# A two-layer encoder trunk: 64 pair sums in the expert routing, the second expert pass's first buffers set apart, weights of the last projections loaded early

### What is the reference?

```python
def peer_ffn(xn, wq, keys, u, v):            # per block of tokens
    q = (xb @ wq).reshape(PEER_BLOCK, PEER_HEADS, 2, PEER_HALF)
    s = jnp.einsum('thsc,hskc->thsk', q, keys)
    top_s, top_i = lax.top_k(s, PEER_TOPK)
    cand = top_s[:, :, 0, :, None] + top_s[:, :, 1, None, :]
    best_s, best_c = lax.top_k(cand.reshape(PEER_BLOCK, PEER_HEADS, PEER_TOPK * PEER_TOPK), PEER_TOPK)
    i1 = jnp.take_along_axis(top_i[:, :, 0], best_c // PEER_TOPK, axis=-1)
    i2 = jnp.take_along_axis(top_i[:, :, 1], best_c % PEER_TOPK, axis=-1)
    e = (i1 * N_KEYS + i2)
    gate = jax.nn.softmax(best_s, axis=-1)
    hid = jnp.einsum('td,tkd->tk', xb, jnp.take(u, e, axis=0))
    wgt = gate * jax.nn.gelu(hid)
    return jnp.einsum('tk,tkd->td', wgt, jnp.take(v, e, axis=0))
...
    bonus = jnp.sum(rh * kh * r_k, axis=-1, keepdims=True) * vh      # rwkv7_mixer
    o = (o + bonus.reshape(B, T, W)) * g
...
    h = h + (p[i] @ ple_w[i]) * jax.nn.sigmoid(rms_norm(h, norm3_g[i]) @ ple_gate[i])   # _trunk
```

### Which lines change?

The routing adds only 64 of the 256 pairs of scores (those whose ranks can be among the best 16), in four rectangles, scans these, and decodes the position with a table of row starts and a mask. The first tile's gates and gelus of the second pass get buffers of their own, its products too, and its loads, its high and low parts come earlier in the orders of SyncE, ScalarE and VectorE. The last block's eight gate stores move from ScalarE to SyncE, ahead of those loads. The reload of constants moves behind four tiles. The first two tiles of weights of the last projections and their input p are loaded at the end of the second pass, p at the end of the memory. The bonus term of the mixing is computed in steps of bonus and gate with a release after each.

```diff
@@ -64,10 +64,14 @@
 for _name, _n in [("ident", P), ("ones", P), ("heads", P), ("iota", P), ("causal", P), ("eye", C),
-                  ("level", LEVELS * C), ("reset", MW), ("fold", DEC)]:
+                  ("level", LEVELS * C), ("reset", MW), ("fold", DEC), ("starts", TOPK)]:
     CN[_name] = _at
...
+CANDS = [(0, 1, 16), (1, 3, 8), (4, 4, 4), (8, 8, 1)]
+STARTS = [0, 16, 24, 32, 40, 44, 48, 52, *range(56, 64)]
+NCAND = 64
@@ -139,6 +143,7 @@
     c[:, CN["reset"]:CN["reset"] + MW] = r[None]
+    c[:, CN["starts"]:CN["starts"] + TOPK] = np.array(STARTS)[None]
     c[:, CN["fold"]:CN["fold"] + DEC] = i[:, None] % DEC == np.arange(DEC)[None]
@@ -304,12 +309,14 @@
         ug = [take(D) for _ in range(NUG)]
+        route_at = aligned(top[0])
         tv = take(QH * TOPK).rearrange("p (q k) -> p q k", q=QH)
...
         bf = take(2 * PH * TOPK).rearrange("p (w q k) -> p w q k", w=2, q=PH)
+        assert aligned(top[0]) - route_at >= 2 * DT
         gsum = take(PH)
@@ -340,16 +347,16 @@
         acc_g = take(D, e_top + 9 * D)
-        gs = [take(DT, A0 + i * DT) for i in range(NV)]
-        gf = [take(DT, A0 + (NV + i) * DT) for i in range(NV)]
+        gs = [take(DT, A0 + i * DT if i else s2_at + D) for i in range(NV)]
+        gf = [take(DT, A0 + (NV + i) * DT if i else s2_at + D + DT) for i in range(NV)]
         wth = [take(DT, A0 + (2 * NV + i) * DT, F32R) for i in range(NV)]
...
         assert 4 * NV * DT <= 2 * KD * DT
-        wf = [take(DT, ge_at + i * DT) for i in range(2)]
+        wf = [take(DT, route_at + i * DT) for i in range(2)]
         acc_d = take(D, s2_at)
+        pT = take(2 * T, words // 8 * 8 - 2 * T).rearrange("p (k t) -> p k t", k=2)
         top[0] = A0
-        pT = take(2 * T).rearrange("p (k t) -> p k t", k=2)
         sg = [take(T) for _ in range(2)]
@@ -546,18 +553,21 @@
+                sp_.wait_ge(gmat_out, (L + 1) * NB * GB)
+                for q in range(8):
+                    sp_.dma_start(gate_d[:, 16 * q:16 * q + 16, (NB - 1) * BLK:DT], stage[:, 16 * q:16 * q + 16, :]).then_inc(gate_saved[q // 2], 16)
...
                     if n < 2:
-                        sp_.wait_ge(ul_ready, (L + 1) * 2 * NK)
+                        sp_.wait_ge(ul_ready, (L + 1) * 2 * NK - 2 + 2 * n)
                     elif n < NV:
-                        for q in range(4):
-                            sp_.wait_ge(gate_saved[q], (L + 1) * 32 * NB)
+                        sp_.wait_ge(gate_saved[0], (L + 1) * 32 * NB)
                     else:
...
                 def load_w(n):
-                    if n == 0:
+                    if n == 1:
                         sp_.wait_ge(half_done, (L + 1) * 2 * NK)
@@ -566,24 +576,32 @@
+                load_w(0)
                 load_v(0)
                 load_v(1)
-                if L + 1 < DEPTH:
-                    back = slice(CN["eye"], CN["eye"] + D)
-                    sp_.dma_start(cn[:, back], const[:, back]).then_inc(const_in, 16)
                 for n in range(NK):
-                    load_w(n)
+                    if n > 0:
+                        load_w(n)
                     if n + 2 < NK:
                         load_v(n + 2)
+                    if n == NV and L + 1 < DEPTH:
+                        back = slice(CN["eye"], CN["eye"] + D)
+                        sp_.dma_start(cn[:, back], const[:, back]).then_inc(const_in, 16)
+                def ple_tile(n):
+                    return wple[L].rearrange("(k p) n -> p k n", p=P)[:, :, bass.ds(n * P, P)]
+                for n in range(2):
+                    weight(L, PLE_0, n, n, ple_tile(n), WK)
+                sp_.dma_start(pT, p[L]).then_inc(p_in, 16)
                 sp_.wait_ge(h_ready, L + 1)
-                sp_.dma_start(pT, p[L]).then_inc(p_in, 16)
                 if L + 1 < DEPTH:
...
                     sp_.dma_start(sm, small[L + 1]).then_inc(small_in, 16)
-                with sp_.Fori(0, PLE_T // 2) as g:
+                with sp_.Fori(1, PLE_T // 2) as g:
                     for j in range(2):
-                        weight(L, PLE_0, g * 2 + j, j, wple[L].rearrange("(k p) n -> p k n", p=P)[:, :, bass.ds((g * 2 + j) * P, P)], WK)
+                        weight(L, PLE_0, g * 2 + j, j, ple_tile(g * 2 + j), WK)
             for k in range(0, KD, 2):
@@ -746,11 +764,15 @@
-                def bonus_gate(m):
+                def bonus(m):
                     pe.wait_ge(bonus_in, L * NT + m + 1)
                     if m > 0:
-                        pe.wait_ge(bonus_read, L * NT + m)
-                    wide(6, hones, TB[4][:, m, :])
+                        pe.wait_ge(bonus_read, 2 * (L * NT + m) - 1)
+                    wide(6, hones, TB[4][:, m, :]).then_inc(wide_done, 1)
+                def gate(m):
+                    if m > 0:
+                        pe.wait_ge(bonus_read, 2 * (L * NT + m))
                     wide(4, mw[:, 4, m * P:(m + 1) * P], zs[:, 13, :]).then_inc(wide_done, 1)
@@ -860,31 +882,37 @@
                     else:
-                        bonus_gate(0)
+                        bonus(0)
+                        gate(0)
                     if new:
...
                     else:
-                        bonus_gate(1)
+                        bonus(1)
                     if new:
...
                         level_x(p - 1, 5)
+                    else:
+                        gate(1)
                     if new:
...
                     else:
-                        bonus_gate(2)
+                        bonus(2)
                     if new:
...
                         step(p - 1)
+                    else:
+                        gate(2)
                     if new:
...
                     if not old:
-                        bonus_gate(3)
+                        bonus(3)
+                        gate(3)
@@ -1390,8 +1418,6 @@
                             gates(b, 4 * hot + 2 * (m % 2) + 1)
-                        elif pair >= PART:
-                            save_gates(NB - 1, 2 + m - 2 * PART)
                         if m == 0:
@@ -1408,17 +1434,12 @@
                         save_gates(b - 1, i)
-                    elif pair == PART - 1:
-                        save_gates(NB - 1, 0)
-                        save_gates(NB - 1, 1)
-                save_gates(NB - 1, 6)
-                save_gates(NB - 1, 7)
...
                     if n < 2:
-                        act.wait_ge(half_done, (L + 1) * 2 * NK)
+                        act.wait_ge(half_done, (L + 1) * 2 * NK - 2 + 2 * n)
                     elif n >= NV:
@@ -1428,13 +1449,13 @@
                 high_v(0)
+                act.wait_ge(half_done, (L + 1) * 2 * NK)
+                high_w(0)
                 act.wait_ge(row_used, L * 2 * DOTS + DOTS)
...
                 av(hid_d, hid_d, ACT.Gelu_apprx_tanh).then_inc(hid_gelu, 1)
-                for n in range(1, NV - 1):
-                    high_v(n)
-                    high_w(n - 1)
-                for n in range(NV - 1, NK):
+                high_v(1)
+                for n in range(2, NK):
                     high_v(n)
@@ -1672,8 +1693,8 @@
                 def bonus_gate(m):
-                    dve.wait_ge(wide_done, wide_of(L, f"bonus_g{m}"))
-                    tt(cut(TB[4][:, m, :], MH), halves(6, MH), cut(v_[:, m, :], MH), ALU.mult)
+                    dve.wait_ge(wide_done, wide_of(L, f"bonus{m}"))
+                    tt(cut(TB[4][:, m, :], MH), halves(6, MH), cut(v_[:, m, :], MH), ALU.mult).then_inc(bonus_read, 1)
                     dve.wait_ge(g_out, L * NT + m + 1)
@@ -1794,12 +1815,13 @@
                         masked(p)
+                    if not old:
+                        bonus_gate(2)
                     if p + 1 < NCHUNK:
...
                     if not old:
-                        bonus_gate(2)
                         bonus_gate(3)
@@ -1859,15 +1881,15 @@
                     def pair_of(q):
-                        return s2[:, q * 256:(q + 1) * 256]
+                        return s2[:, q * NCAND:(q + 1) * NCAND]
...
                         b3 = bf[:, w, 0:heads, :].rearrange("p q k -> p (q k)").unsqueeze(2).to_broadcast([P, picks, TOPK])
-                        i3 = iota[:, 0:TOPK].unsqueeze(1).to_broadcast([P, picks, TOPK])
-                        tt(eq3, b3, i3, ALU.is_equal)
-                        dve.drain()
-                        tfs = tf[:, 0:n].rearrange("p (q w) k -> p q w k", w=2)
-                        tt(eq, eq, tfs[:, :, w, :].unsqueeze(2).to_broadcast(shape), ALU.mult)
+                        i3 = (iota[:, 0:TOPK] if w else const_of("starts", TOPK)).unsqueeze(1).to_broadcast([P, picks, TOPK])
+                        tt(eq3, b3, i3, ALU.is_equal if w else ALU.is_ge)
+                        dve.drain()
+                        tfs = tf[:, 0:n].rearrange("p (q w) k -> p q w k", w=2)[:, :, 1, :] if w else ba[:, 0, 0:heads]
+                        tt(eq, eq, tfs.unsqueeze(2).to_broadcast(shape), ALU.mult)
                         dve.drain()
```

(50 more changed lines are left out.)

### What did one profiled run look like?

The page is one execution under the profiler, slowest core; times in us unless marked ns, Lnnn a source line. Parts: engine busy times, 40 slices in busy tenths (PEclk is TensorE's granted clock), DMA queues, the critical chain, the costliest instruction groups (busy, mean ns, idle before and its releaser), DMA issues.

```text
span 3963.7 us, 65204 instructions
## 1 busy us (share of the span) xinstructions
PE 3637.4 (92%) x24642; PEld 3264.2 (82%) x24642; DVE 2935.8 (74%) x6122; ACT 1667.0 (42%) x3091; POOL 926.2 (23%) x742
## 2 busy tenths in 40 slices
PE   8889998898989799999898899988989897999998
PEld 8867897898989688888797778988989896888877
DVE  5765329999898588888367643299998996988873
ACT  4322223393948433333233222234939393333331
POOL 3200131232323233333032002212323242333320
PEclk9998999999999899999999989989999998999999
DMA  3200235789897999998221002456898989999971
GB/s 120 59 2 5 60 119 172 248 271 338 267 334 265 340 387 380 378 382 311 78 80 49 2 5 69 134 183 237 283 327 277 324 285 355 394 382 379 377 262 63
DMA packets 544662, 890.18 MB, mean 225 GB/s; under 512 B 37824, under 2 KB 361952, under 8 KB 543584
## 3 DMA queue, kind: packets, MB, share of 16 engines
q1 hardware_dynamic: 311872, 444.98, 31.8%
q0 software_dynamic: 92416, 336.17, 24.2%
q10 hardware_dynamic: 140064, 104.88, 8.1%
HBM read 778.20 MB, written 107.67 MB: 223 GB/s over the span
## 4 chain that ended last, share of the span: by engine, by line
PE 70%; DVE 18%; DMA 4%; ACT 3%; issue 2%; ACTq 2%; DVEq 1%; POOL 1%; SPq 0%
PE ps L1026 27%; PE ps L673 10%; PE ps L950 7%; PE ps L657 7%; PE ps L987 4%; PE ps L953 4%; DVE m L1954 3%; DMA expert_inputs<-m 3%; DVE m L1965 2%; PE ps L649 1%; PE ps L792 1%; PE ps L680 1%; PE ps L802 1%; PE ps L805 1%; DVE m L1870 1%
## 5 line engine op out<-in xcount | busy, mean ns | idle before, releaser
L1026 PE MATMUL ps<-m,m 128*128 128x512 f32 x4608 | 1070.7, 395 | 45.6 <-DVE m L2026 45.6
L1026 PEld LDWEIGHTS ps<-m,m 128*128 128x128 f32 x4608 | 869.5, 189 | 246.6 <-issue 44.0
L950 PE MATMUL ps<-m,m 128*128 128x384 f32 x4096 | 841.2, 348 | 2.1 <-ACT m L1321 2.0
L950 PEld LDWEIGHTS ps<-m,m 128*128 128x128 f32 x4096 | 735.3, 195 | 4.6 <-ACT m L1321 4.1
L634 POOL DMA_INDIRECT m<-in_u,m x320 | 353.9, 1106 | 1093.0 <-DVE m L1965 898.0
L953 PE MATMUL ps<-m,m 128*128 128x384 f32 x2048 | 463.5, 349 | 121.4 <-DVE m L1954 121.3
L1424 ACT ACTIVATE m<-m 128x1024 fp32r<-128x1024 f32 x256 | 271.4, 1060 | 667.8 <-PE ps L1026 631.1
L634 POOL DMA_INDIRECT m<-in_v,m x320 | 361.4, 1129 | 777.4 <-DVE ps L2038 551.6
L953 PEld LDWEIGHTS ps<-m,m 128*128 128x128 f32 x2048 | 374.7, 196 | 140.9 <-DVE m L1954 140.8
L673 PE MATMUL ps<-m,m 128*128 128x272 f32 x3648 | 467.0, 289 | 7.8 <-ACT m L1092 4.6
L673 PEld LDWEIGHTS ps<-m,m 128*128 128x128 f32 x3648 | 461.2, 189 | 11.7 <-issue 5.4
(11 more groups left out here) (264 smaller groups left out, 3980.2 us busy)
## 6 DMA issues: line engine op xcount, KB each, us to landing
m<-in_ut SPq DMA_DIRECT2D x512, 256.0 KB, 5.1
m<-in_v SPq DMA_DIRECT2D x256, 512.0 KB, 6.4
expert_inputs<-m ACTq DMA_DIRECT2D x256, 192.0 KB, 4.5
gate_matrix<-m ACTq DMA_DIRECT2D x48, 1024.0 KB, 10.0
m<-gate_matrix SPq DMA_DIRECT2D x256, 192.0 KB, 5.3
m<-expert_inputs SPq DMA_DIRECT2D x256, 192.0 KB, 7.6
m<-in_w_in SPq DMA_DIRECT2D x44, 512.0 KB, 3.8
m<-in_wq SPq DMA_DIRECT2D x32, 512.0 KB, 3.8
```

The source lines that it names most:

```text
L950: mm(ps[:, j, 0:DT], uh[j][:, k, :], x_[:, k, :], start=(k == 0 and x_ is xh), stop=False)
L1026: last = mm(ps[:, 2 * t + a, :], lhs[s][:, t * BLK:(t + 1) * BLK], rhs[s][:, a * 512:(a + 1) * 512], start=(n + w == 0), stop=(n == NK - 1 ...
```

### What were the times without the change?

| what | value |
|---|---|
| median of 3 runs | 3962.35 us (3959.05 to 3964.64) |
| profiled execution, its own time | 3965.49 us |
| its span | 3963.7 us |
| granted clock of TensorE, mean | 0.961 |
| busy: TensorE, VectorE, ScalarE, GpSimd | 92%, 74%, 42%, 23% |
| chain that ended last, by engine | PE 70%, DVE 18%, DMA 4%, ACT 3% |
| TensorE's matmuls of the first pass in layer 0 end, those of the second begin | 1323.9 us, 1343.9 us |
| second wait there, before the second tile | 3.3 us |
| one store of `gate_matrix` | 1024 KB, 10.0 us from issue to landing |

### Faster or slower?

Change in run time: -1.2%.

| what | before | changed |
|---|---|---|
| median of 4 runs each | 3963.49 us (3959.05 to 3971.33) | 3924.16 us (3915.34 to 3927.38) |
| ratio to before, 95% interval | | 0.988 (0.9862 to 0.9899) |
| profiled execution, its own time | 3965.49 us | 3925.24 us |
| its span | 3963.7 us | 3923.4 us |

The kernel became 39 us faster by the medians and 40 us by the profiled executions; 73 us were forecast, and the time lies 10 us above the range. The ratio of the record is not the quotient of the two medians, which is 0.990; by it the gain is 48 us (40 to 55). For this change the text goes by the medians and the profiled executions. These are TensorE's waits in the changed kernel (waiting line, releaser, total us, times, longest). L981 and L978 are the low and high products of the first pass, L1054 the products of the second.

The account below looks back on a forecast made before the run. TensorE was taken as busy 92% of the span, so the gain had to come out of its waits: 36 + 16 + 18 + 3 = 73 us, giving 3889 us, range 3866 to 3914.

Parts of the forecast that it names:

- The routing: First expert pass, both layers: 64 pair sums shorten VectorE's work and so TensorE's wait for low parts of u; 36 us.
- The early weights: Last projections: weights loaded into slots idle through the second pass remove nearly all of TensorE's 18.1 us wait; 18 us.
- 7 us and three times 3.5 us: Routing saving per layer: some 7 us in the first route, VectorE-limited throughout, and 3.5 us in each of three later ones.
- The passage between the passes: Start of second pass: separate first-tile buffers win 4 to 5 us, a second wait of 3.3 us goes; 16 us together.
- The finer bonus steps: Mixing: the same VectorE work reordered into finer steps, against 12.1 us of TensorE waits put down to the bonus; 3 us.

### Why was the prediction wrong?

The main cause of the gain is the routing with 64 pair sums: alone it made the kernel before 37 us faster (ratio 0.9906). The early weights and input of the last projections are worth some 22 us more; that figure comes from the stretches behind the second pass, and no run isolates it. The main causes of the shortfall are two: TensorE's wait between the first and the second expert pass, which grew where it was forecast to shrink, and the mixing, which became longer.

**The routing, forecast 36 us: right in size, half wrong in kind.** (The forecast's own parts, 7 us and three times 3.5 us in each of two layers, add up to 35.) VectorE's scans at 64 columns take 207 to 219 ns (estimated 210), the four rectangles of pair sums 1.1 us in place of 2.3, and the decoding costs about 1.9 us more. The first passes became 35.3 us shorter in the changed kernel. The prediction took all of this as idle time of TensorE. In fact its wait for the low parts of u fell by 28.0 us, and 11.7 us of that came back as a new wait for ScalarE's gelu. ScalarE waits there until its output buffer has been stored to `expert_inputs`: that wait rose from 72.9 to 94.5 us. The other half of the gain came because the same 6,144 products took 16.9 us less time. By the clock records of the two traces 303 of them began at the lower of the two clocks before, and 188 after the change; such a product takes 522 ns in the mean, one at the full clock 339 ns. The full DMA engines are the likely cause of the new wait, but no run isolates it. This is a stretch of the changed kernel, then one of the kernel before (columns: length, busy us and instructions of PE, PE's loads, DVE, ACT, POOL, then clock, DMA share, GB/s). Both are full; the changed kernel, in which VectorE delays TensorE less, has 55 us of it at a time, while in the kernel before the 55 us that follow the row shown stand at 0.89 and 299 GB/s:

```profile
895.00:950.00 55.00, 51.13 (x286) 48.91 (x285) 46.69 (x194) 18.32 (x36) 13.41 (x12) 1.00 1.08 381
```

```profile
900.00:940.00 40.00, 37.88 (x214) 36.69 (x213) 36.03 (x141) 13.86 (x27) 9.16 (x8) 1.00 1.08 380
```

**The passage between the passes, forecast 16 us less: it became 4 us longer in all, and this is the step that failed most.** The prediction let the separate buffers of the first tile win 4 to 5 us of TensorE's first wait and 3.3 us of a second one per layer. The second waits, 3.3 and 2.6 us, did go, and the second passes became 5.9 and 3.0 us shorter. But the first wait grew from 20.0 to 26.6 us in layer 0 and from 19.7 to 26.0 in layer 1. The forecast's terms were 27 us for the eight stores of the last gates, begun 20 us before the first pass ends, which leaves about 8 us from the last store to the first product if the wait is to be 15 to 16 us. The stores did take 27.9 us. But two terms were mis-sized. The stores cannot begin 20 us before the pass ends: the last gates are there only 15.5 us before it, in the kernel before as well. And from the issue of the last store to the first product pass 14.1 us. The first tile's loads wait in SyncE's queue behind all eight stores, they share the engines with those of the next tiles, and then the high and low parts follow. Measured, 27.9 + 14.1 - 15.5 gives the wait of 26.5 us. Before the change the loads of v went past the stores, which were in another queue, and TensorE waited for ScalarE, whose work stood behind its own stores. With four of the eight stores moved behind tiles 8 to 44 the wait fell to 10.7 us and the kernel took 3894.25 us, 30 us less than as changed; with all eight stores back on ScalarE the wait was 22.7 us. So of the 26.6 us some 16 are due to the four stores that stand ahead of the first loads without need; the choice of the queue alone is worth 4.

The Trainium skill, "DMA: Bandwidth & Descriptors", section "Queues, rings and completion order", says that SyncE and ScalarE each own a ring on the same 16 DMA engines, and that each engine consumes a ring's descriptors in order. The traces agree: the first tile's loads, issued behind the stores from 1324.88 us on, let VectorE begin at 1333.31 us and ScalarE at 1336.08 us, while the engines ran full at 299 GB/s.

**The early weights, forecast 18 us less: 22 us.** All 18.1 us of waiting for the weights went. The rest is mostly clock: after 11.2 us of idleness the first eight products of the last projections took 3.97 us, without it 2.10 us. These are the rows of the kernel before and of the changed one (start, length, what, idle time ahead of it):

```profile
1900.86 3.97 PE L657 MATMUL ps<-m,m 128*128 128x272 f32 x8 [11.19 <-DMA m<-in_wple]
```

```profile
1879.39 2.10 PE L675 MATMUL ps<-m,m 128*128 128x272 f32 x8 [0.52 <-DVE m L2103]
```

**The finer bonus steps, forecast 3 us less: nothing gained, possibly 6 us lost.** The 12.1 us of waiting on which the forecast rested are no wait for the bonus: the VectorE line that ends them (`tilde`) prepares the first chunk's scaled inputs, ahead of any bonus step, and the wait stayed at 12.1 us. What the finer steps did shorten are TensorE's waits for the bonus itself, from 13.7 to 5.7 us. Yet the mixing stretches became 14.6 us longer together. The bonus wait before, and then both rows of the changed kernel (waiting line, releaser, total us, times, longest):

```profile
PE ps L680 <- DVE m L1679: 13.7, 6, 2.4
```

```profile
PE ps L789 <- DVE m L1719: 12.1, 2, 6.1
...
PE ps L698 <- DVE m L1697: 5.7, 4, 1.5
```

Putting the coarse steps back in the changed kernel did not bring the time back (3922.3 us, mixing 220.0 and 214.0 us); the finer steps alone on the kernel before cost 6 us (1 to 12). Over four profiled kernels with finer steps the stretches lay between 209.1 and 216.3 us (mean 214.0), over four with coarse ones between 205.5 and 220.0 us (mean 210.0), and 14.1 us lay between two executions of the same instructions. That spread goes with the granted clock, which in these stretches of small products steps between 1.2 and 2.4 GHz. Its mean is 0.89 in the stretches of 205.5 to 207.9 us, 0.83 in those of 214.0 to 214.2 us with finer steps and 0.80 in the one of 220.0 us; TensorE's same 3,264 products were busy for 178.5 us in the first stretch of the kernel before and for 188.4 us in that of the changed one. These are parts of the stretches of layer 0 in the kernel before, then in the changed one (length, TensorE busy, clock, DMA share, GB/s):

```profile
260.00:300.00 40.00, 37.49 (x848) 1.00 0.01 3
300.00:340.00 40.00, 37.79 (x778) 0.90 0.01 3
```

```profile
260.00:300.00 40.00, 37.90 (x774) 0.91 0.01 3
300.00:340.00 40.00, 38.52 (x688) 0.74 0.01 2
```

The changed kernel did 164 products fewer in these 80 us at about the same busy share; 100 more lay ahead of them, so that it was 64 behind at 340 us. The Trainium skill, "TensorE: Matmul & The Clock Gate", section "What's actually happening", says that a monitor of recent activity gates the clock to one of two levels, on a schedule of its own that does not start with the kernel; the two executions of equal instructions, 205.9 and 220.0 us, agree with that. Whether the finer steps make the drops more frequent, or only moved them, is open. For the first speaks that the mean clock is 0.81 to 0.85 in all eight stretches with finer steps and 0.87 to 0.89 in the six with coarse steps and the old tiles, stores and loads; against it that it is 0.80 and 0.85 in the changed kernel with coarse steps.

Added up from the profiled executions, the forecast missed 20 us at the passage and 18 us at the mixing, and was 4 us too low on the last projections; with 1 us elsewhere that is the 33 us between the 73 forecast and the 40 there, or 39 by the medians.

### What carries over to other kernels?

When stores are moved to the queue that also loads, count what stands ahead of the first load that someone waits for: here eight stores of 1 MB cost 3.5 us each, and four of them could wait for the next stage, which became at most 2 us longer by it. Place the start of a transfer by the instruction that makes its data, not by the end of the stage. Before a wait is counted as won, look up which step of the program its releaser is: the 12.1 us put down to the bonus belonged to another step and stayed. For a stage of many small products, take the spread of its length from several executions before giving a reordering a price; one pair of profiles showed 14.6 us that further runs bear out in part at most.

### What did the runs show of the hardware?

- Issuing itself can take as long as the transfer while the DMA engines are full: SyncE stood 27.9 us in issuing eight stores, and in the kernel with deferred stores a single load behind one store took 8.8 us to issue. ScalarE, when it issues, is held with all its work: 16.0 us with the stores on its queue, behind one store of 192 KB and three of 1 MB.
- Stores of 1 MB in rows of 512 bytes left at 1 MB per 3.5 us with the engines full, about 300 GB/s; in another stretch, with loads among the transfers, the same engines moved 381 GB/s.
- TensorE gained twice when pauses went: in the first pass 16.3 us less idleness came with 16.9 us of shorter busy time for the same products.
- The same instructions of the mixing took 205.9 and 220.0 us, and after equal work up to 224 us the executions went apart with the clock: 0.72 and 0.53 in the next 18 us.
